# Final adds of the first half: the eight row sums and roots at the end of the down projection, instead of between the v groups of the second half

## The diff under test

The eight sums of the first half (VectorE) and their eight roots (ScalarE) stand at the end of its down projection. ScalarE's queue of later work is gone, and its v stage holds the GELUs alone. The reciprocals and the final adds stay where they were, one piece at each v group on VectorE. The second half's end is as before.

```diff
     def scalar_program(e):
-        later = Later()
-
-        def bg(n):
-            for what, blk, k in later.take(n):
-                if what == "final" and k % 2 == 0:
-                    final_root(blk, k // 2)
...
         def v_stage(blk):
             for j in range(4):
                 for n in range(NTT):
-                    bg(1 if blk == 1 else 0)
-                    if j == 3 and n == 0:
-                        bg(99)
                     e.wait_ge(*group.at("v", blk, j, n))
...
                     if blk == 1 and oq == 3:
                         final_root(1, n)
             if blk == 0:
-                later.finals(0)
+                for n in range(NTT):
+                    final_root(0, n)
...
+        def final_sum(blk, n):
+            e.wait_ge(*act_d.at("square", blk, 3, n))
+            e.tensor_reduce(out=stat[:, 64 + 4 * n:65 + 4 * n], in_=stat[:, 64 + 4 * n:68 + 4 * n], axis=AX.X, op=ALU.add).then_inc(
+                *dve_e.inc("sum", blk, n))
+
         def final(blk, k):
             nb = len(x1p[blk])
             n, buf, rs = k // 2, x1p[blk][k % nb], stat[:, 64 + 4 * (k // 2):65 + 4 * (k // 2)]
             if k % 2 == 0:
-                e.wait_ge(*act_d.at("square", blk, 3, n))
-                e.tensor_reduce(out=rs, in_=stat[:, 64 + 4 * n:68 + 4 * n], axis=AX.X, op=ALU.add).then_inc(*dve_e.inc("sum", blk, n))
+                if blk == 1:
+                    final_sum(blk, n)
                 e.wait_ge(*act_d.at("root", blk, n))
...
             if blk == 0:
+                for n in range(NTT):
+                    final_sum(0, n)
                 later.finals(0)
```

## The program it belongs to

```python
h = rmsnorm(x, pre_norm1_g) * (1.0 + scale1) + shift1
z = h @ w_in
u, v, q_lat, kv_lat, k_pe, g_a, g_b = jnp.split(z, IN_SPLITS, axis=-1)
y_a = gmlp_spatial_gating(gelu(u), gelu(v), ...) @ w_branch_a   # layernorm of v over its 2048 columns, W_s * mask
...
ffn = (jax.nn.silu(gate_h) * val_h) @ w_down
x = x + gate2 * rmsnorm(ffn, post_norm2_g)      # the final adds
```

## Where the time went without the edit

| | before |
|---|---|
| time, median of 3 runs | 4732.4 us (4730.01 to 5138.23) |
| the profiled execution: its own time | 4733.3 us |
| its span on the slowest core (core 2) | 4731.8 us |
| spans of the eight cores | 4698.8 to 4731.8 us |
| TensorE matmuls, busy | 4253.1 us (90%) |
| VectorE, busy | 1777.3 us (38%) |
| ScalarE, busy | 1501.0 us (32%) |
| v matmuls (L444), both halves | 238.8 us busy, 47.4 us idle before them, until ScalarE's L801 |

### Profiler output for the unedited kernel

How to read it: one execution, slowest core, us unless ns; L and a number is a source line. 1 busy time by engine, 2 the same in 40 slices (tenths; PEclk the granted TensorE clock), 3 DMA queues, 4 the chain that set the end, 5 groups by cost and what they waited for, 6 DMA issues and landing times.

```text
span 4731.8 us, 62841 instructions; the slowest of 8 cores (4698.8 to 4731.8 us)
## 1 busy us (share of the span) xinstructions
PE 4253.1 (90%) x23034; PEld 2070.1 (44%) x23034; DVE 1777.3 (38%) x3122; ACT 1501.0 (32%) x2709; POOL 111.4 (2%) x209
## 2 busy tenths in 40 slices
PE   1569898999988999999957999999999799999996
PEld 1334344554433444444423444566544344444442
DVE  0344435544355555520013202443222555555002
ACT  0331332440034444410123101566501444444000
POOL 0000000000000000000000000000000000000000
PEclk9979999999999999999987999999999899999998
DMA  9555773135555333334562333101343633433344
GB/s 174 122 95 97 148 159 65 35 83 114 116 156 113 75 72 78 77 62 78 118 183 64 72 74 63 25 18 26 72 81 72 182 72 72 82 79 61 76 100 142
DMA packets 46441, 432.17 MB, mean 91 GB/s; under 512 B 5152, under 2 KB 5184, under 8 KB 19136
## 3 DMA queue, kind: packets, MB, share of 16 engines
q0 software_dynamic: 25488, 328.22, 36.9%
q1 hardware_dynamic: 20656, 99.93, 6.1%
HBM read 718.57 MB, written 37.77 MB: 160 GB/s over the span
## 4 chain that ended last, share of the span: by engine, by line
PE 78%; DMA 10%; DVE 5%; ACT 3%; issue 2%; SPq 0%; DVEq 0%; POOL 0%; ACTq 0%; POOLq 0%
PE ps L691 25%; PE ps L707 11%; PE ps L496 9%; PE ps L507 8%; PE ps L476 4%; PE ps L444 3%; PE ps L630 3%; PE ps L656 2%; PE ps L615 2%; PE ps L616 2%; DMA sb_wslot<-w_ada 2%; PE ps L544 2%; DMA out<-sb_scr 2%; PE ps L573 1%; PE ps L582 1%
## 5 line engine op out<-in xcount | busy, mean ns | idle before, releaser
L691 PE MATMUL ps<-sb_mrg,sb_wslot 128*128 128x512 bf16 x5632 | 1218.8, 380 | 0.6 <-ACT sb_scr L944 0.5
L691 PEld LDWEIGHTS ps<-sb_mrg,sb_wslot 128*128 128x128 bf16 x5632 | 551.6, 98 | 667.3 <-issue 5.1
L1316 DVE SCALAR_TENSOR_TENSOR sb_scr<-sb_scr,sb_cols 128x512 f32<-128x512 f32 x704 | 528.7, 751 | 543.5 <-ACT sb_scr L944 505.6
L496 PE MATMUL ps<-sb_big,sb_wslot 128*128 128x512 bf16 x2048 | 475.3, 386 | 37.4 <-DMA sb_wslot<-w_ag 24.0
L507 PE MATMUL ps<-sb_big,sb_wslot 128*128 128x512 bf16 x2048 | 462.9, 379 | 0.0
L707 PE MATMUL ps<-sb_wslot,sb_big 128*128 128x512 bf16 x2048 | 455.1, 379 | 0.0
L943 ACT ACTIVATE sb_scr<-ps 128x512 f32<-128x512 f32 x352 | 210.7, 599 | 676.5 <-PE ps L691 295.5
L496 PEld LDWEIGHTS ps<-sb_big,sb_wslot 128*128 128x128 bf16 x2048 | 202.5, 99 | 286.2 <-issue 56.4
L707 PEld LDWEIGHTS ps<-sb_wslot,sb_big 128*128 128x128 bf16 x2048 | 200.5, 98 | 242.1 <-issue 0.8
L507 PEld LDWEIGHTS ps<-sb_big,sb_wslot 128*128 128x128 bf16 x2048 | 200.4, 98 | 241.6
L855 ACT ACTIVATE sb_scr<-ps 128x512 f32<-128x512 f32 x128 | 76.5, 597 | 700.5 <-PE ps L496 700.3
(11 more groups left out here) (208 smaller groups left out, 3963.5 us busy)
## 6 DMA issues: line engine op xcount, KB each, us to landing
sb_wslot<-w_up POOLq DMA_DIRECT2D x44, 2048.0 KB, 12.6
sb_wslot<-w_ada POOLq DMA_DIRECT2D x24, 2048.0 KB, 17.1
sb_wslot<-w_down POOLq DMA_DIRECT2D x28, 1408.0 KB, 9.4
sb_scr<-x SPq DMA_DIRECT2D x32, 1024.0 KB, 6.9
sb_wslot<-w_uv POOLq DMA_DIRECT2D x16, 2048.0 KB, 16.1
sb_wslot<-w_ag POOLq DMA_DIRECT2D x16, 2048.0 KB, 14.7
sb_wslot<-w_bg POOLq DMA_DIRECT2D x16, 2048.0 KB, 13.5
sb_wslot<-w_out POOLq DMA_DIRECT2D x8, 2048.0 KB, 12.9
```

The source lines that it names most:

```text
L496: ins = e.matmul(pg, lhsT=wv[:, kc, 256 + oc * 128:256 + (oc + 1) * 128], rhs=h[:, :, kc, :], start=(kc == 0), stop=(kc == KC - 1))
L691: ins = e.matmul(out, lhsT=wv[:, kc, c0:c0 + 128], rhs=mrg[:, kc, t * 512:(t + 1) * 512], start=(kc == 0), stop=(kc == KC - 1))
L1316: ins = e.scalar_tensor_tensor(out=yb[gv], in0=hb[gv][:, tap + t * 512:tap + 512 + t * 512], scalar=cols[:, C_CW + 88 * tap + ch:C_CW + 88 ...
```

## Forecast, written ahead of the run

TensorE, freed from ScalarE's order, was taken to be bound by final adds, mixing weights and mask ahead of the column sums: 16 us gained less some 3 for a slow restart, so 13 us; forecast 4719 us, between 4703 and 4733.

## Measured

The edit hardly moved the run time (-0.22%).

The ratio of the changed kernel to the kernel before is 0.9978, with a 95% interval of 0.9969 to 0.9988: about 10 us of 4732 (4732.4 x 0.0022 = 10.4; by the interval 6 to 15). The lowest time is 4718.4 us against 4729.94 in the same comparison.

What follows compares the result with a forecast made beforehand.

Steps and rivals of the forecast that it cites:

- chain of order: v stage of the second half: TensorE waits for GELUs behind roots, sums and final adds; without this, v groups end at 2467, not 2526.5 us.
- caps the gain: Ahead of the column sums: the mixing weights' load waits for the last final add, so not all of 59.5 us come out.
- one weight load more: Final adds: the u load issued ahead of the mixing weights falls into them, about 7 us more (13.4 less 6.3), ending at 2498.
- The mixing weights alone: Behind the last final add: their transfer takes perhaps 9 us, an estimate between 5 and 15.2 us; the mask then takes 2.
- slow restart of TensorE: After over 40 us of waiting TensorE restarts slowly, which takes some 3 us off the gain.
- the prediction's sum: Adds end at 2498, then mixing weights 9 and mask 2: column sums near 2510 instead of 2526.5, 16 us gained.
- The strongest way to the other side: Weight loads stretch two or three more stores to 13 us, mixing weights take 15: column sums after 2526.5, kernel ends at 4738 us.

## Afterwards

### Why the prediction was right, and which of its sizes was off

**What the change removed.** The prediction said that TensorE was held by a chain of order: GELU behind root, root behind row sum, row sum behind the final adds of earlier rows. That was right. TensorE's waits for ScalarE in the v groups were 46.7 us on the mean of the cores and are 0.0; the 480 matmuls of thirty groups take 103.76 us in one piece. With the sums early and the roots put back between the GELUs TensorE still did not wait, and the u stage started as early as with all of the change (211.0 us after the first v matmul; 213.4 there and 220.0 before). So the roots and their table loads of 1.28 us cost nothing that shows; the wait for a sum that stood behind the adds in VectorE's order did.

**Why so little of it was left.** The prediction said that the column sums (small matmuls ahead of the last two v groups, which read the masked mixing weights) would then wait for the load of these weights, which waits for the last final add, and that this caps the gain. That was right, and is the main cause of the measured 10 us: the waits for ScalarE went, and a wait for the mixing weights took their place. On the mean of the cores the column sums start 153.8 us after the first v matmul, 50 us behind the 103.8 us that TensorE needs by itself, and only 8.4 us sooner than before (162.2). With the mixing weights put elsewhere and loaded early, the column sums started at 103.6 us and a stall of 58 us stood ahead of the mixing instead: the end of the adds holds that too, through the load of `bs`, the rows added to the column sums, which waits for it as well, and through what comes behind that load.

The prediction did not say why the mixing weights were late before. On the slowest core they were issued at 2507.0 us, 15.6 us behind the last add, since GpSimd first had to issue a weight load that waited for TensorE itself. This wait went with the change, and that, with a transfer of 9.4 us instead of 15.7, is why column sums that hang on later adds still start sooner.

**What the faster TensorE set off.** The prediction let one weight load more fall into the adds and charged 7 us for it (a stretched store of 13.4 us less one of 6.3). The direction was right and the size too small: this is the mis-sized term. The last add started 13.5 us later in relation to the v stage (140.5 for 127.0 us; 11.5 on cores 4 to 7). With that one load held back until the adds were done they ended 9.0 us sooner and the kernel took 0.9955 of the time before; with two held back 19.5 us sooner and 0.9901 (0.994 by the traced stage). So a weight load of 2 MB beside the adds costs 9 to 10.5 us, not 7. The row that gave 7 was one store of one core; after the change the slowest core showed stores of 14.7 to 18.6 us beside a load, 9 to 13 us more than the 5.6 us alone.

**The smaller terms.** The mixing weights alone were put at 9 us between the issue and the mask; the waits for them were 7.75 to 10.52 us on the eight cores, so the size was right. For the slow restart of TensorE 3 us were taken off; on the mean of the cores the last two v groups took 8.27 us after the wait and the column sums 1.87, where before they took 7.07 and 1.06, so it was 2.0 us (1.4 to 2.9).

**The number.** In the prediction's sum the column sums start 16 us sooner; in the traces it is 8.4, and of the 7.6 us between them 6.5 are the adds (13.5 for 7). From the first v matmul to the u stage 6.6 us are gained, where 13 were forecast. The time shows 10, and the profiled execution has less of the gain than others (its cores took 4711.9 us on their mean, in the others 4707.3 to 4708.8). So the mechanism was right, but that the time came within 3 us of the forecast is in part luck, and the stated range, 4703 to 4733 us, would have held an unchanged time too.

**The strongest way to the other side.** It was that the loads pulled forward stretch the stores so much that the column sums start no sooner than before. On the slowest core of the profiled execution that came true: its column sums start 162.9 us after the first v matmul, against 158.0 us on the same core before. It did not decide: the mixing weights no longer had a weight load beside them (10.4 us there instead of 17.2), and on the other seven cores the column sums start 2.6 to 17.9 us sooner.

### What to carry to other kernels

An engine that waits in program order for another engine's slow work is worth freeing, but first follow what the freed engine will wait for next: here the same transfers held the next stage through another buffer, and of 47 us of waits 10 came out. A compute engine that runs faster also frees its buffers sooner, so its prefetches move forward into whatever transfers were under way; charge each such load by its whole effect on the chain beside it, and where its data is not needed for long, issue it behind the transfers that something waits for. On top of the change studied here, one more line that held two loads back started the u stage another 19 us sooner, against the 6.6 us of the change.

### What the runs showed of the hardware

A load of 2 MB on GpSimd's queue slows the small loads and stores of the adds on SyncE's queue: on the slowest core before, a store of 512 KB mostly took 5.3 to 7.3 us without such a load and 13.4 and 14.0 us beside one; on the slowest core after, 14.7 to 18.6 us beside one. While they overlapped, each queue got about as many packets through (89 and 92 in 11 us), the load's of 16 KB and the adds' of 4 KB.

TensorE's granted clock, by stretch, on the slowest core of the changed kernel (columns: stretch, length and busy us (instructions) of TensorE matmuls, weight loads, VectorE, ScalarE and GpSimd, granted clock, DMA share, GB/s):

```profile
2362.00:2465.00 103.00, 103.00 (x479) 46.71 (x478) 12.95 (x30) 22.16 (x41) 2.11 (x4) 1.00 0.83 172
2466.00:2524.00 58.00, 0.00 (x0) 0.00 (x0) 11.53 (x19) 0.17 (x1) 2.11 (x2) 0.53 0.59 168
2524.00:2527.00 3.00, 2.43 (x18) 1.99 (x19) 1.74 (x7) 0.00 (x0) 0.42 (x1) 0.50 0.00 0
2527.00:2534.00 7.00, 6.88 (x31) 2.89 (x29) 2.49 (x10) 0.62 (x2) 0.00 (x0) 0.97 0.00 0
```

While TensorE stood for 59 us the clock fell to half, 1.2 GHz; the column sums ran at 0.50 and the two groups behind them again at 0.97. A single long wait so cost 1.4 us of slow matmuls on this core, 2.0 us on the mean of the cores. The shorter waits of before had each a slow start of its own. On the slowest core of before two groups of 16 matmuls, 6.96 us at the free step, took 8.4 to 9.4 us behind each of six waits of 3 to 12 us, as in

```profile
2447.08 8.36 PE L444 MATMUL ps<-sb_wslot,sb_big 128*128 128x512 bf16 x32 [3.05 <-ACT sb_big L801]
2462.09 9.38 PE L444 MATMUL ps<-sb_wslot,sb_big 128*128 128x512 bf16 x32 [6.65 <-ACT sb_big L801]
```

and the 192 behind the seventh 43.73 us instead of 41.8. That is 12 us in all, and L444's busy time fell from 238.8 to 226.2 us.
